# Issuing the matrix-memory state stores from GpSimd instead of the sync engine

**Profiler page.** The page is one execution under the profiler, slowest core; times in us unless marked ns, Lnnn a source line. Parts: engine busy times, 40 slices in busy tenths (PEclk is TensorE's granted clock), DMA queues, the critical chain, the costliest instruction groups (busy, mean ns, idle before and its releaser), DMA issues. The chain is left out here.

```text
span 3233.8 us, 34975 instructions
## 1 busy us (share of the span) xinstructions
PE 2869.3 (89%) x13359; PEld 1627.6 (50%) x13359; DVE 1003.6 (31%) x1990; ACT 507.6 (16%) x886; POOL 145.1 (4%) x159
## 2 busy tenths in 40 slices
PE   8999999889995999999978769987996996979993
PEld 5677766533333777666752254453444443543331
DVE  2102223211113222210045564455456443221113
ACT  2002210211112111001021131131113110031111
POOL 0000000000000000000000020002002000000001
PEclk9999999989996999999988779998998998989997
DMA  5333433588995332443319919956992995389997
GB/s 159 107 114 110 143 111 108 197 323 347 357 404 200 117 120 74 121 133 121 113 71 408 409 66 370 407 200 219 401 365 80 384 409 196 129 325 393 356 381 251
DMA packets 297233, 752.24 MB, mean 233 GB/s; under 512 B 45696, under 2 KB 105676, under 8 KB 287412
## 3 DMA queue, kind: packets, MB, share of 16 engines
q1 hardware_dynamic: 282348, 677.48, 57.0%
q0 software_dynamic: 8960, 65.02, 5.0%
q10 hardware_dynamic: 5792, 7.90, 0.7%
HBM read 676.70 MB, written 199.44 MB: 271 GB/s over the span
## 5 line engine op out<-in xcount | busy, mean ns | idle before, releaser
L2668 DVE SCALAR_TENSOR_TENSOR ring<-ring,small,psum 128x512 f32<-128x512 f32 x512 | 355.9, 744 | 411.9 <-PE psum L2610 411.1
L1257 PE MATMUL psum<-x_norm,ring 128*128 128x320 f32 x1280 | 347.7, 434 | 0.0
L1257 PEld LDWEIGHTS psum<-x_norm,ring 128*128 128x128 f32 x1280 | 244.0, 191 | 102.1 <-issue 1.9
L2014 PE MATMUL psum<-x_norm,ring 128*128 128x320 f32 x1024 | 278.9, 435 | 6.5 <-DMA ring<-in_l_w_up 6.5
L306 PE MATMUL psum<-x_norm,ring 128*128 128x320 f32 x1024 | 278.5, 435 | 4.0 <-DVE x_norm L242 4.0
L2014 PEld LDWEIGHTS psum<-x_norm,ring 128*128 128x128 f32 x1024 | 195.4, 191 | 88.7 <-DMA ring<-in_l_w_up 7.1
L306 PEld LDWEIGHTS psum<-x_norm,ring 128*128 128x128 f32 x1024 | 196.2, 192 | 86.3 <-issue 6.2
L2610 PE MATMUL psum<-ring 72*128 72x512 bf16 x512 | 184.7, 411 | 30.9 <-DVE ring L2668 22.0
L2599 PE MATMUL psum<-ring,x_norm 128*32 128x256 f32 x2048 | 176.0, 418 | 25.5 <-DMA ring<-in_state_mlstm_C 24.9
L701 PE MATMUL psum<-ring,x_norm 128*64 128x512 f32 x896 | 196.4, 594 | 0.0
L701 PE MATMUL psum<-arena,x_norm 128*64 128x512 f32 x768 | 168.9, 594 | 3.8 <-DMA arena<-in_moe_w_up 3.8
(11 more groups left out here) (456 smaller groups left out, 2958.5 us busy)
## 6 DMA issues: line engine op xcount, KB each, us to landing
ring<-in_state_mlstm_C SPq DMA_DIRECT2D x256, 512.0 KB, 7.7
out_s_m_C<-ring SPq DMA_DIRECT2D x256, 512.0 KB, 7.3
ring<-in_l_w_up SPq DMA_DIRECT2D x64, 1024.0 KB
ring<-in_moe_w_gate SPq DMA_DIRECT2D x112, 512.0 KB
ring<-in_moe_w_up SPq DMA_DIRECT2D x112, 512.0 KB
arena<-in_moe_w_down SPq DMA_DIRECT2D x112, 512.0 KB
arena<-in_moe_w_gate SPq DMA_DIRECT2D x96, 512.0 KB
arena<-in_moe_w_up SPq DMA_DIRECT2D x96, 512.0 KB
```

Of the source, the lines that this page charges most:

```text
L1257: mm = pe.matmul(m.psum[:, t, 0:T], slots[:, s, k, t * P:(t + 1) * P], m.XN[:, KPS * s + k, :], start=(s == 0 and k == 0), stop=(s == SLOT ...
L2014: mm = pe.matmul(m.psum[:, t, 0:T], slots[:, s, k, t * P:(t + 1) * P], m.XN[:, KPS * s + k, :], start=(s == 0 and k == 0), stop=(s == SLOT ...
L2668: dve.scalar_tensor_tensor(part_c, part_c, wcol[:, h, bass.ds(b, 1)], m.psum[:, 5 + e, :], ALU.mult, ALU.add).then_inc(updated, 1)
```

**Timings so far.**

| what | value |
|---|---|
| time, median of 3 runs (lowest, highest) | 3236.48 us (3234.03, 3241.61) |
| profiled execution: time, span | 3235.64 us, 3233.8 us |
| TensorE matmul busy (whole span) | 2869.3 us, 89% |
| VectorE, ScalarE, GpSimd busy | 1003.6, 507.6, 145.1 us |
| HBM read, written | 676.70 MB, 199.44 MB |
| TensorE idle until a state chunk landed: whole span | 65.5 us, 64 times |
| the same in head 0's loop (weight loads + matmuls) | 40.4 + 24.9 us |
| loop of head 0, of head 3 (first to last update by VectorE, about) | 1687 to 1872 us, to 2691 us |
| state load, state store: issue to landing, median | 7.7 us, 7.3 us |

**Computes.**

```python
def step(carry, inp):          # one chunk; per sequence and head, C is 1024 x 1024
    C, n, m = carry
    ...
    num = wprev[..., None] * jnp.einsum('bhtd,bhde->bhte', qc, C) + jnp.einsum('bhts,bhse->bhte', s, vc)
    ...
    C = wC[..., None, None] * C + jnp.einsum('bhsd,bhse->bhde', kc * wS[..., None], vc)
    n = wC[..., None] * n + jnp.einsum('bhs,bhsd->bhd', wS, kc)
    return (C, n, mL), h
```

**Patch.** The sync engine no longer waits for VectorE's updates nor issues the 256 state stores; it waits for the slot's store to land and issues the loads, the down weights and the prompt rows. GpSimd issues the stores, chunk by chunk, each after its update. It masks the queries of sequences 0 and 1 first, and those of sequence b + 2 after the stores of sequence b.

```diff
@@ -2535,8 +2535,6 @@
 
                 def sequence(b, more):
                     for c in range(HC):
-                        sp.wait_ge(updated, b * (2 * HC) + (2 * c + 4))
-                        sp.dma_start(one(c_out, b)[h, c], c_slot[:, c, :]).then_inc(stored[c], 16)
                         if c < LAG:
                             if h or b:
                                 sp.wait_ge(stored[c - LAG + HC], b * 16 + base)
@@ -2568,10 +2566,15 @@
                 pool.tensor_copy(columns, ones_at)
                 pool.drain()
                 pool.wait_ge(read, 1)
+                one_sequence(0)
+                one_sequence(1)
                 for b in range(B):
-                    if b >= 2:
-                        pool.wait_ge(read, b)
-                    one_sequence(b)
+                    for c in range(HC):
+                        pool.wait_ge(updated, b * (2 * HC) + (2 * c + 4))
+                        pool.dma_start(c_out[b, h, c], c_slot[:, c, :]).then_inc(stored[c], 16)
+                    if b + 2 < B:
+                        pool.wait_ge(read, b + 2)
+                        one_sequence(b + 2)
 
             @block.tensor
             def _(pe):
```

**Forecast.** The prediction took full DMA engines to bound head 0's loop and saw no TensorE chunk waits in heads 1 to 3. It summed -3 + 1 = -2 us, from 3236 to about 3234 us, range 3214 to 3256.

**Outcome.** The kernel needs nearly the same time, 0.45% more.

The kernel after takes 3253.22 us (median of five runs, 3245.82 to 3256.67) against 3238.29 us before (median of five runs in the same comparison): ratio 1.0045, 95% interval 1.0034 to 1.0057, 15 us slower. The profiled execution has a span of 3252.7 us.

What follows compares the result with a forecast made beforehand.

Steps and rivals of the forecast that it cites:

- the loops gain nothing in heads 1 to 3: State-chunk loops of heads 1 to 3: TensorE waits for no chunk, busy 85.78 of 90 us, DMA share 1.02; gain nothing.
- next to nothing in head 0: First half of head 0's loop: DMA share 1.01 at 400 GB/s, which earlier issue cannot raise; only the second half can fill.
- 3 us of gain from a second half of head 0's loop: Head 0's loop, second half: share 0.95 at 379 GB/s, 90 us could be 85; upper bound 5 us, 3 taken.
- the cost: Each head's last store: GpSimd issue 0.57 against 0.34 us, transfer set up in software; leaves later, 1 us in all.
- strongest way to a slower kernel: Four loops: GpSimd's stores compete with loads, throughput 3% lower, some 22 us, 3258 us; chance of slower 0.27.

**Why the prediction was wrong.**

The main cause: behind every head's loop all engines meet at a barrier, and GpSimd reaches it through a drain (an instruction before its signal) that waits until the transfers which GpSimd issued have landed. As the last act of the loop is now a 512 KB store by GpSimd, its drain takes 3.84 to 4.34 us instead of 0.77 us, starts last instead of 45 us early, and holds every engine: the last drain ends 4.1 to 4.6 us behind VectorE's last update instead of 0.5 us, 14.8 us more over four heads. The ends of the four loops take 15.5 us more, the four loops 1.6 us less, and the measured medians differ by 14.9 us. Two runs show it from both sides: with only the last store of each head given to GpSimd (4 of 256) the kernel took 3251.98 us, ratio 1.0049 (1.0030 to 1.0068); with the last eight of each head given back to the sync engine, and 224 left on GpSimd, 3239.06 us, ratio 1.0006 (0.9997 to 1.0016).

Point by point:

- The prediction said that the loops gain nothing in heads 1 to 3, as TensorE does not wait for a chunk there, and next to nothing in head 0, as the DMA engines are full. That held: the loops of heads 1 to 3 changed by at most 0.5 us, and TensorE was busy for 185.6 of some 196 us of head 1's loop before and after. The Trainium skill, "DMA: Bandwidth & Descriptors", section "Issuing engines are not separate DMA queues", says that transfers run on the same 16 DMA engines whoever issues them, and that another issuer saves the sequencer's time alone; the trace agrees where the DMA engines were the limit (loop of head 0: share 1.00 before and after, 400 and 395 GB/s).
- It took 3 us of gain from a second half of head 0's loop in which the DMA engines had room, share 0.95 over 1780 to 1870 us. That was misread: the loop's last update starts at 1857.1 us, not near 1872 us as the table of the time before has it. Up to there the engines were full, and only the 12 us behind it were not:

```profile
1780.00:1858.00 78.00, 62.25 (x368) 18.70 (x366) 41.90 (x60) 10.77 (x16) 1.33 (x2) 0.78 1.02 412
1858.00:1870.00 12.00, 10.98 (x26) 7.28 (x27) 8.85 (x34) 2.86 (x8) 2.02 (x3) 0.58 0.47 161
```

So there was no room to fill. That loop was 1.9 us shorter after the change, while TensorE waited longer for chunks in it, 72.7 us against 65.3 us; but it took 166.1 and 167.4 us also with all its stores on the sync engine and a transfer added at its end, against 169.4 us before, so the 1.9 us show nothing. With 224 stores moved there was no gain that can be measured.
- The step that failed is the cost: "the last store of each head leaves a little later, an estimate of 1 us in all". I priced GpSimd's issue by the time that its rows show, 0.57 us against 0.34 us, and looked for the cost in how the loop is paced. But what the rows of an issue show is not the transfer. The Trainium skill says so too ("Perfetto Trace Analysis", section "DMA Instruction — SWDGE (GPSIMD)": the shown end is that of writing the descriptors, not of moving the data); the trace agrees that the data come later, 0.53 us shown against a landing 2.9 us after the issue in the quiet end of a loop. The wait of the barrier for that landing was not in the sum at all: the term measured 15.5 us, not 1 us.
- Its strongest way to a slower kernel was a throughput 3% lower that lengthens the loops; the time it gave (3258 us) lies near the measured one by chance. In the loops of heads 1 to 3 the rate did fall, from 383 to 386 GB/s before to 374 to 375 GB/s after, with about 1.6 MB more moved ahead of the first update; but no loop got longer by more than 0.5 us.

What could have told: the profile before showed which engine the barrier waits for. GpSimd's drain ended 45 us before it (1813.2 against 1858.4 us in head 0), the sync engine's drain ended then and took 0.12 us, right behind a store that landed only at 1862.45 us. The question not asked was whether GpSimd's drain is as indifferent to its own transfers as the sync engine's. The same trace holds the answer at the end of an earlier block (L519), behind six transfers that GpSimd issued (window 980 to 1012 us; last line: of the six):

```profile
L519 POOLq DRAIN  x1: 17762/17762/17762, 986.8 to 986.8; - x1
...
L641 POOL DMA_INDIRECT ring<-y_slots,small x6: 901/945/992, 985.2 to 991.5; - x6
...
DMA to landing us min/median/max: 5.7/10.0/12.7
```

The last of the six was issued at 991.46 us and landed at 1004.11; GpSimd's drain ended at 1004.61 us, 0.50 us behind it. (The drain's row starts before the last issues, so its end is what tells.)

**What to carry over.**

When a transfer moves to another engine, price not only its issue but what that engine does next: a block's end, a drain or a barrier behind a GpSimd-issued transfer cost the transfer's whole time to landing here, while the sync engine's drain behind its own store took 0.12 us. Look in the trace before for the same pair, an issue and a drain, at another place. Where GpSimd must issue stores, let the last ones before a barrier go through the sync engine, or leave enough other work between them and the barrier to hide the landing. And where the DMA engines were at a share of 1.00, in head 0, another issuer did not make the transfers faster (400 GB/s before, 395 after).

**What the runs showed of the hardware.**

GpSimd's drain waits for landing, and a nearly empty transfer does not make it cheap: behind 512 bytes it took 2.6 us, behind 512 KB 3.0 us, behind 2 MB copied within HBM 9.2 to 9.8 us (quiet ends of loops; with one landing late, in head 0, 4.5 and 4.3 us behind 512 bytes and 512 KB), each ending 0.08 to 0.09 us after the last landing. With more transfers issued by GpSimd ahead of the last it ended later: 0.94 us after the landing with all state stores on GpSimd, 0.61 us with the last sequence's on the sync engine, 0.50 us behind six transfers of an earlier block; why, no run here shows.

For one such transfer the Trainium skill ("DMA: Bandwidth & Descriptors", section "Anatomy of one DMA — SWDGE (gpsimd) path") gives about 2.0 us plus bytes at 436 GB/s: an estimate of 2.0 us for 512 bytes and 3.2 us for 512 KB by that formula. From issue to landing the traces show 2.5 us for 512 bytes (head 2) and 3.0 us for 512 KB (median), so the size's part is smaller here and the fixed part larger.
